# Projection quarters placed one place earlier among the attention steps, from the ninth W_in slab on

**Profile.** How to read it: one execution, slowest core, us unless ns; L and a number is a source line. 1 busy time by engine, 2 the same in 40 slices (tenths; PEclk the granted TensorE clock), 3 DMA queues, 4 the chain that set the end, 5 groups by cost and what they waited for, 6 DMA issues and landing times.

```text
span 1515.4 us, 19288 instructions
## 1 busy us (share of the span) xinstructions
PE 1415.4 (93%) x7120; PEld 839.6 (55%) x7120; DVE 545.8 (36%) x1102; ACT 419.1 (28%) x672; POOL 338.8 (22%) x148
## 2 busy tenths in 40 slices
PE   6878799999999999999978888999999999999998
PEld 4666678744454444444466666786445444444443
DVE  5977744321121121121179776544112112112121
ACT  5344464411111111111154544644111111111111
POOL 4754566400000000000067445581000000000000
PEclk9989999999999999999989999999999999999999
DMA  6433418979999999999934334388899999999993
GB/s 227 167 112 112 167 64 303 357 306 427 428 426 428 429 429 428 428 429 429 336 107 147 111 112 174 112 333 332 363 428 427 428 428 428 429 428 428 429 429 150
DMA packets 71255, 479.40 MB, mean 316 GB/s; under 512 B 11920, under 2 KB 12944, under 8 KB 46352
## 3 DMA queue, kind: packets, MB, share of 16 engines
q1 hardware_dynamic: 70464, 477.86, 77.1%
q10 hardware_dynamic: 720, 0.63, 0.1%
HBM read 477.42 MB, written 1.05 MB: 316 GB/s over the span
## 4 chain that ended last, share of the span: by engine, by line
PE 77%; DVE 12%; DVEq 5%; issue 3%; ACT 2%; DMA 1%; ACTq 0%; SPq 0%
PE bank L869 30%; PE bank L904 15%; PE bank L855 8%; PE bank L638 4%; PE bank L639 4%; PE bank L640 4%; PE bank L917 4%; DVE xs L1265 2%; DVEq L1269 2%; DVE qkv L1275 2%; DVE xs L1267 1%; PE bank L877 1%; PE bank L739 1%; PE bank L884 1%; PE bank L708 1%
## 5 line engine op out<-in xcount | busy, mean ns | idle before, releaser
L1159 POOL TENSOR_TENSOR w_lo<-ring,w_hi 128x1024 fp32r<-128x1024 f32 (+1 forms) x144 | 338.6, 2371 | 692.5 <-ACT w_hi L985 692.3
L869 PE MATMUL bank<-ring,qkv 128*64 128x512 f32 x2048 | 453.6, 595 | 0.2 <-DVE qkv L1556 0.2
L869 PEld LDWEIGHTS bank<-ring,qkv 128*64 128x64 f32 x2048 | 141.4, 137 | 260.4 <-issue 255.8
L904 PE MATMUL bank<-ring,qkv 128*64 128x512 f32 x1024 | 226.8, 594 | 4.1
L638 PE MATMUL bank<-w_hi,h_hi 128*128 128x512 f32 (+1 forms) x448 | 180.7, 403 | 8.5 <-ACT qkv L1028 6.7
L639 PE MATMUL bank<-w_lo,h_hi 128*128 128x512 f32 (+1 forms) x448 | 175.8, 393 | 0.0
L640 PE MATMUL bank<-w_hi,h_lo 128*128 128x512 f32 (+1 forms) x448 | 174.9, 390 | 0.0
L985 ACT ACTIVATE w_hi<-ring 128x1024 fp32r<-128x1024 f32 (+1 forms) x144 | 143.6, 1014 | 71.0 <-PE bank L640 58.3
L904 PEld LDWEIGHTS bank<-ring,qkv 128*64 128x64 f32 x1024 | 84.6, 137 | 125.8 <-issue 125.8
L855 PEld LDWEIGHTS bank<-gates,xs 128*128 128x128 f32 x1024 | 116.7, 192 | 28.5 <-DVE y_lo L1579 24.3
L855 PE MATMUL bank<-gates,xs 128*128 128x128 f32 x1024 | 122.8, 278 | 3.9 <-DVE gates L1519 3.9
(11 more groups left out here) (185 smaller groups left out, 1275.6 us busy)
## 6 DMA issues: line engine op xcount, KB each, us to landing
ring<-w_e_up SPq DMA_DIRECT2D x64, 2048.0 KB, 19.9
ring<-w_e_gate SPq DMA_DIRECT2D x64, 2048.0 KB, 19.7
ring<-w_e_down SPq DMA_DIRECT2D x62, 2048.0 KB, 18.5
ring<-w_in SPq DMA_DIRECT2D x26, 2048.0 KB, 7.8
ring<-w_out SPq DMA_DIRECT2D x4, 2048.0 KB, 9.6
ring<-w_proj_c SPq DMA_DIRECT2D x4, 1024.0 KB, 7.7
ring<-w_e_down SPq DMA_DIRECT2D x4, 1024.0 KB, 28.7
ring<-w_proj_a SPq DMA_DIRECT2D x4, 512.0 KB, 3.5
```

What stands on the lines that cost most here:

```text
L869: mm = nc.tensor.matmul(bank[4 + m][SLOTS * e:SLOTS * e + SLOTS, :], xgT[:, c, SLOTS * e:SLOTS * e + SLOTS], slab(j, 2 * m + e)[:, W * c:W ...
L904: mm = nc.tensor.matmul(bank[7 - h][SLOTS * e:SLOTS * e + SLOTS, :], hidT[:, c, SLOTS * e:SLOTS * e + SLOTS], slab(j, 4 + e)[:, D * c + W ...
L1159: nc.gpsimd.tensor_tensor(w_lo[:, n % QBUFS, 0:w], ring[slot_of(n // 4)][:, w * (n % 4):w * (n % 4) + w], w_hi[:, n % QBUFS, 0:w].bitcast( ...
```

**Starting point.**

| | us |
|---|---|
| median of 3 runs | 1516.96 (1515.73 to 1519.23) |
| the profiled execution | 1517.18 |
| its span in the profile | 1515.4 |
| TensorE busy | 1415.4 (93%) |
| VectorE busy | 545.8 (36%) |
| ScalarE busy | 419.1 (28%) |
| GpSimd busy | 338.8 (22%) |

**Task.**

```python
hn = rms_norm(x, norm_g)
proj = hn @ w_in                         # 1024 x 6728, fp32
(qa, ka, va, qb, kb, vb, qi, ki, wi, q1, q2, k1, k2, vc, ga, gb, gc) = jnp.split(proj, split_points(), axis=-1)
...
a1 = jax.nn.softmax(jnp.where(causal, s1, -jnp.inf), axis=-1)
a2 = jax.nn.softmax(jnp.where(causal, s2, -jnp.inf), axis=-1)
a = (a1 - lam * a2).astype(v.dtype)      # differential attention, "C1" and "C2" in the kernel
...
o_c = (rms_norm(o_c, diff_subln_gain) * (1.0 - lam_init)).reshape(b, s, C_W)
merged = (jax.nn.sigmoid(ga) * (o_a @ w_proj_a)
          + jax.nn.sigmoid(gb) * (o_b @ w_proj_b)
          + jax.nn.sigmoid(gc) * (o_c @ w_proj_c))
return x + merged @ w_out
```

**Change tried.** Only the list ORDER changes. From slab 9 on, quarters move forward in the order of the steps: quarters 38 and 39 stand in front of turn 4, quarters 40 and 41 in front of turn 5, quarter 45 in front of values 9 and quarter 46 in front of scores 11. Quarters 50 and 51 stand around probs 11, so that heads follows values 11 directly. No instruction is added or taken away.

```diff
--- before.py
+++ after.py
@@ -153,18 +153,14 @@
     step(("probs", 6), ("scores", 7), ("values", 6))
     piece((8, 0))
     step(("probs", 7), ("quarter", 34), ("values", 7), ("roots", 4), ("quarter", 35))
-    piece((9, 0))
+    piece((9, 0), (9, 1))
     step(("turn", 4))
-    piece((9, 1))
-    step(("turn", 5), ("quarter", 40), ("scores", 8), ("quarter", 41))
-    step(("scores", 9))
-    piece((10, 1))
-    step(("probs", 9), ("scores", 10), ("values", 9))
-    piece((11, 0))
-    step(("scores", 11))
-    piece((11, 1))
-    step(("quarter", 48), ("probs", 11), ("quarter", 49), ("values", 11))
-    piece((12, 1))
+    piece((10, 0))
+    step(("turn", 5), ("scores", 8), ("quarter", 42), ("scores", 9), ("quarter", 43), ("quarter", 44))
+    step(("probs", 9), ("scores", 10), ("quarter", 45), ("values", 9))
+    step(("quarter", 46), ("scores", 11), ("quarter", 47))
+    piece((12, 0))
+    step(("quarter", 50), ("probs", 11), ("quarter", 51), ("values", 11))
     step(("heads",))
     piece((13, 0), (13, 1))
     return steps
```

**Predicted.** The prediction took TensorE, nearly full in the projection, as the bound. Its terms summed to +4.4 us per layer, twice +8.8, less about 1 us for the clock: 1525 us, 8 times in 10 within 1516 to 1532.

**Effect.** Run time went up by 2.0%.

The changed kernel takes 1548.43 us (median of 4 runs, 1547.1 to 1549.83) against 1516.35 us for the kernel before in the same measurement (1514.01 to 1519.23). The ratio is 1.0198, with a 95% interval of 1.0176 to 1.0219: slower by 30 us. The prediction said slower, but 1525 us.

What follows compares the result with a forecast made beforehand.

Steps and rivals of the forecast that it cites:

- Two quarters fill 5.4 us of the wait at turn 4.: In front of turn 4: quarters 38 and 39 fill 5.4 us of TensorE's 6.78 us wait, -5.4 us per layer.
- Scores 8 waits 1.2 us.: Right behind turn 5: scores 8 waits for ScalarE's two 0.6 us copies, about +1.2 us per layer.
- Scores 11 needs the mask of map 10: 2.4 us.: At scores 11: only quarter 46 now covers the wait for the mask of map 10, +2.4 us per layer.
- Quarter 48 waits 2.5 us for its bank.: At quarter 48: its bank must be copied out by ScalarE, busy with map 11's exponentials, +2.5 us per layer.
- Quarter 44 waits about 1 us: At quarter 44: it likewise waits behind exponentials, about +1.0 us per layer.
- The heads wait 3.9 us, as nothing covers the last scaling any more.: At the head transposes: VectorE's last scaling, once covered by quarters 50 and 51, is now waited for, +3.9 us per layer.
- Small waits of 1.2 us go away.: In each layer's changed stretch: small TensorE waits disappear, -1.2 us per layer.
- Less about 1 us for the slower clock that follows today's wait.: Behind turn 4: the slower TensorE clock following the 6.78 us wait goes away, about 1 us off the total.
- The expert stage shifts along.: Behind the changed layers' steps: the expert stage is bound by TensorE and moves by the same time.
- The way to the other side: Strongest counter-case: early maps, clock kept up, waits at scores 11 and quarter 48 near zero; -3 us per layer, 1511 us.

**Why the prediction was right in its direction and wrong in its size.**

The change put two projection quarters in front of the transposes of group 4 (turn 4), and left fewer quarters to cover the waits behind it, down to none between the last values and the transposes of the attention outputs (the heads). The prediction of 1525 us (1516 to 1532) weighed a filled wait at turn 4 against new waits at five later steps, and called it slower. It is slower, at 1548.43 us, by 1.98% (1.76% to 2.19%).

**The main cause** of the measured loss is that VectorE's rotations, for which turn 4 and turn 5 wait, are held up by GpSimd. GpSimd makes the low parts of the weights three quarters ahead of TensorE. When TensorE takes two more quarters before turn 4, GpSimd's next subtractions start while VectorE rotates. From the second half of group 4 on, four rows of VectorE's operations then took 2.0 to 2.2 us longer each (2.70 instead of 0.69 us for one of 128x512), where one had before. With the four low parts that meet them cut to 8 columns, the changed kernel took 1.0065 of the time before instead of 1.0198: 20 of the 30 us by the ratios, 15 us between the two profiles. The same cut in the old order changed nothing (1.0005), and in the changed kernel TensorE waited for no low part there, so it was not GpSimd's own lateness. The Trainium skill, in "SBUF — State Buffer", section "Who interferes with whom", says that a VectorE instruction with two inputs in SBUF contends with a GpSimd instruction that reads SBUF, and in "🔬 SBUF: two separate sides" that the pair of ports is an exclusive lock for the whole instruction. The traces agree: both of these operations read two SBUF tensors, and beside a GpSimd operation of 2.39 us VectorE's took 2.85 us, beside one of 1.60 us 1.62 us, and with 8 columns 0.69 us.

Step by step, per layer:

- "Two quarters fill 5.4 us of the wait at turn 4." This step failed, and it is the one that put the time outside the range: without the collision the same order took 1.0065 of the time before, some 1526 us. The wait shrank from 6.78 to 5.60 us only, and a new one of 2.30 us stood at turn 5, because the release that TensorE waited for moved by 6.3 us itself. Counted over both turns, a gain of 5.4 us turned into a loss of 0.9 us. With the low parts cut to 8 columns the wait at turn 4 was 1.44 us and the 5.4 us were there. The prediction took VectorE's time as fixed, though the trace before had the same operation at 2.85 us beside GpSimd and at 0.69 us without it.
- "Scores 8 waits 1.2 us." It waited 0.74 us.
- "Scores 11 needs the mask of map 10: 2.4 us." Right, 2.07 us.
- "Quarter 48 waits 2.5 us for its bank." It waited 1.22 us, because quarter 47 ran slowly in front of it. With values 9 put back in front of quarter 45 the wait at scores 11 was gone, quarter 47 ran at the higher clock and quarter 48 waited 2.16 us; in the run with the heads' wait filled, where the first layer's quarter 47 ran at the higher clock too, it waited 2.77 us. "Quarter 44 waits about 1 us": 0.53 us.
- "The heads wait 3.9 us, as nothing covers the last scaling any more." Right, 3.78 us.
- "Small waits of 1.2 us go away." Right: 0.34 us in front of values 9 and 0.87 us in front of quarter 47 stood before the change and not after it.
- "Less about 1 us for the slower clock that follows today's wait." This step failed too, with the wrong sign. The slow stretch behind turn 4 stayed, and two of the new waits, at scores 11 and at the heads, got one of their own; the one of 2.30 us at turn 5 did not. Behind the 2.07 us wait at scores 11 the next matmuls of 128x512 started some 0.43 us apart, and 0.23 us from the seventh on: the two clock levels, 1.2 and 2.4 GHz. The head transposes took 3.63 us instead of 1.91, and from the heads to the next transposes the layer took 30.81 us at a granted clock of 0.78, where it had taken 27.47 us at 0.88. Filled with matmuls whose result nobody reads, the same wait left 26.27 us at 0.94, and the kernel took 1.0127 instead of 1.0198, some 11 us less. The wait itself stayed as long as it was. The Trainium skill, in "TensorE: Matmul & The Clock Gate", section "What's actually happening", says that the throttled state is the default and that activity releases it; the run with the filled wait agrees.
- "The expert stage shifts along." Right: from probs 7 on, the projection and attention of the two layers explain 28.2 of the 30.8 us between the profiles. Another 3.1 us, ahead of the changed steps of the second layer, stand in the old order with the low parts cut as well.
- The way to the other side was also mis-summed. With the waits at scores 11 and at quarters 44 and 48 at nothing, the prediction's own terms give -5.4 +1.2 +3.9 -1.2 = -1.5 us per layer, or -2.0 with the clock, so 1513 us and not 1511. The forecast does not rest on it.

The second cause, then, is the uncovered wait at the attention output with the slow stretch behind it. The last part of the change alone, on the kernel before, took 1.0105 (1.0079 to 1.0131), some 16 us; its trace shows 7 us per layer, 3.8 us of wait and 3.1 us of slower clock directly behind it. Per layer, the account is a gain of 5.4 us at turn 4 and 1.8 us up to turn 5, without the collision (both as measured with the low parts cut); a loss of 8.1 us by the collision; 4.7 us from turn 5 to probs 11; 3.9 us of wait at the heads; and 4.5 us from there to the experts. The sum is 14.0 us.

Without the collision the kernel was 1.0065 of before, some 10 us slower, and the prediction's sum of 7.8 us is near to that. This is luck: from probs 7 to the heads that kernel lost only 1.35 us in the first layer, where the prediction has 4.4 us less the clock, as turns 4 and 5 gained 7.2 us and not 5.4. It lost 5.0 us more behind the heads, at a granted clock of 0.74 instead of 0.88, which the prediction does not have. It was a sum for a machine in which GpSimd does not touch VectorE.

What stays open: the exact price of the middle part (values 9 behind quarter 45), as the kernel without it took 1.0176 of the time before (1.0143 to 1.021), which cannot be told from 1.0198; and the clock from run to run. The window behind the heads was 30.6 to 30.8 us long in two kernels and 32.4 to 33.7 us in three others, with the same work behind the same wait, and the kernel with the low parts at half width, whose turn 5 came 4.8 us earlier, took 1547.01 us in its single run and lost all of it to slower stretches. The 1.2 us between the merged branches and the first expert, which appear in some of the profiles and not in others, were not followed up.

**What to carry to other kernels.**

Before a wait is filled, check that what it waits for will not move: ask which helper engine runs ahead of the work that is pulled forward, and whether its operations then meet those on which the wait hangs. Here 5.4 us of work put into a 6.8 us wait shortened it by 1.2 us. And an uncovered wait on TensorE is to be counted with the slow stretch behind it, which for the heads cost 3.1 to 6.2 us beside the wait of 3.8 us.

**What the runs showed of the hardware.**

- With operations queued on both engines, VectorE and GpSimd took turns. Beside GpSimd's train of four, VectorE got through one operation for each of GpSimd's (2.73 and 2.70 us for 128x512, 0.69 us alone), while the train took 10.52 us, 2.63 us each instead of 2.39.
- After the 2.07 us wait at scores 11 TensorE's clock was at its lower level: matmuls of 128x512 started 0.43 us apart, and 0.23 us apart from the seventh on. After the 2.30 us wait at turn 5 it was at the higher one (eight transposes in 1.09 us, where turn 4 took 1.97). In the kernel with the heads' wait filled, the same steps behind the same wait at scores 11 ran at the higher level (1.14 us for the scores instead of 1.47). The length of a wait alone did not tell which it would be. That row, and two pairs of neighbours from quarter 47 in the changed kernel's timeline, by their starts:

```profile
219.31 1.14 PE L704 MATMUL bank<-qkT 64*128 64x256 f32 x8 [2.08 <-DVEq L1330]
```

```profile
221.19 0.63 PE L636 MATMUL bank<-w_hi,h_lo 128*128 128x512 f32 x1
221.62 0.63 PE L634 MATMUL bank<-w_hi,h_hi 128*128 128x512 f32 x1
...
223.34 0.39 PE L636 MATMUL bank<-w_hi,h_lo 128*128 128x512 f32 x1
223.57 0.39 PE L634 MATMUL bank<-w_hi,h_hi 128*128 128x512 f32 x1
```

- In the stretch behind the heads, with 48 matmuls of 72 columns in its first part, the granted clock was 0.88 even in the kernel before, with no wait over 0.6 us in it.
